# Delta rule's level steps: one row of an own tile's products behind each four small block products instead of a whole own tile behind each step

## The chip, the cores and the metric

The kernel runs on the 8 NeuronCores of one Trainium2 chip. The cores don't talk to each other: each computes 256 of the 2048 output tokens, and for that reads all tokens up to its own ones (tokens are shifted so that each core's own ones stand last). The time is device microseconds of the slowest core; the shown time is the median of three runs.

## The reference

One decoder block on x (1, 2048, 1024), float32: RMS norm, one input projection, branch A (a gated delta rule with 4 heads of 128), branch B (differential attention), gates, output projection, residual. What matters here is branch A, in its chunked form:

```python
k_beta = k * beta[..., None]
L = jnp.where(strict, jnp.einsum('bhnid,bhnjd->bhnij', k_beta, k) * decay, 0.0)
t_inv = lax.linalg.triangular_solve(eye + L, eye, left_side=True, lower=True, unit_diagonal=True)
u = jnp.einsum('bhnij,bhnje->bhnie', t_inv, v_beta)
w = jnp.einsum('bhnij,bhnjd->bhnid', t_inv, k_beta * jnp.exp(g)[..., None])
# then a scan over the chunks: v_new = u - w S;  S = S * exp(g_last) + k_decay^T v_new
```

Beside it a core needs, for its own 256 tokens only, other columns of `h @ w_in`: queries of branch A, the gates z_a and z_b, and the merge gates.

## The kernel before

The work around the change is `phase_chan_delta`. It first projects keys and values of all 2048 tokens (32 turns of 24 products each), and in step with them makes L for 16 chunks of 128 tokens and 4 heads: 64 units. The inverses of the units come in three stages: blocks of 32 by substitution on VectorE, then two levels of block products on TensorE.

The levels run twice, for two groups of 32 units (`levels(0)`, `levels(1)`), each with four steps: `level5_first`, `level5` (from blocks of 32 to blocks of 64: products of 32x32), `level6_first`, `level6` (from 64 to 128: products of 64x64). A step has two passes n of PK = 16 units m, with 2, 3, 1 and 1 products per unit. They are float32, and the trace shows each as two MATMUL records: 128, 192, 64 and 64 records per step. Behind a pass ScalarE copies its PSUM banks (T5; X and Y; T6; Y), and the same pass of the next step waits for these copies (s_t5c, s_y5c, s_t6c, s_y6c). Behind `levels(0)` the chain of states runs over chunks 0 to 7, behind `levels(1)` over 8 to 15 (`state(t)`).

**Own tiles** fill TensorE's time in this chain: 28 tiles x of 128 columns of `w_in` for the core's own tokens. A tile is KT = 8 rows c of three float32r products (high and low parts, `split3`) of 128x128 by 256 (260 for queries), that is 24 MATMUL records, into one of two banks of `ps_own`. Tiles 0 to 3 are queries, 4 to 11 the z gates, 12 to 27 the merge gates. Before its row 0, a tile waits for its weights' low half (s_wlo) and for the reader of the tile two before it, which frees the bank: VectorE's taps for a query (s_conv), ScalarE's activation for another tile (s_row). One tile stands ahead of the first step and one behind each step (group 0: 0, and 1 to 4; group 1: 13, and 14 to 17); in `state(t)` a tile stands in thirds between the chain's products.

What a tile waits for is made by `event(x)` on three queues, each in order. SP: stores, then the load of tile x+5's weights (512 KB, once the low half of tile x+2 is done). ScalarE: behind the copies of a step `event(x)` copies tile x out (for a query: `start_taps(x)`, `activate(x-1)`, `square(x-3)`), then makes the high half of tile x+3, which waits for that DMA. VectorE: for a query, three `add_taps` of x, then the low half of tile x+2. ScalarE runs event(0) behind the copies of level5_first, event(1) behind those of level5 and so on; in group 1 these are 13 to 16. VectorE's event(x) for a query waits for ScalarE's `start_taps(x)`.

Names in the trace: `cd_ps_own` is an own tile's bank, `kv_hi`, `kv_lo`, `h_hi`, `h_lo` are weights and activations in halves (tiles take turns in slots of both), `dl_psA` the banks of the levels and states, `dl_T` is T5, `early_left` holds Xc and Yc. Lines 58 to 60 are `split3`, 965 ScalarE's copy, 1125 the low half, 1149 the taps, 1250 VectorE's placing of blocks, 1004 the copy out of a gate row, 1440 and 1441 level5_first, 1452 to 1454 level5, 1466 level6_first, 1478 level6, 1507, 1523 and 1548 the chain's products, 1382 a query's or value's transpose.

Of the kernel before, what the change touches and what calls it, by code (L numbers as in the profile page):

```python
# [31 lines left out]
KT = D_MODEL // P  # L32
# [23 lines left out]
def split3(nc, out, w_hi, w_lo, x_hi, x_lo, first, last):  # L56

    nc.tensor.matmul(out, w_hi, x_hi, start=first, stop=False)  # L58
    nc.tensor.matmul(out, w_hi, x_lo, start=False, stop=False)  # L59
    return nc.tensor.matmul(out, w_lo, x_hi, start=False, stop=last)  # L60
# [458 lines left out]
def phase_chan_delta(nc, k, ins, h_hi, h_lo, release_h, w_in, key_bias, s):  # L519
# [24 lines left out]
    PER = PASSES // GROUPS  # L544
    OWN0 = Q - OT
    STREAMS = range(HEADS)
    PK = HEADS * Q
# [45 lines left out]
    CHUNK_TILE = {t: LEVEL_TILES + t if t < EARLY else 2 * LEVEL_TILES + t for t in range(TT)}  # L593
    LATE_TILES = range(2 * LEVEL_TILES + TT, OWN_TILES)
# [5 lines left out]
    with ExitStack() as ctx:  # L600
# [73 lines left out]
        s_t5, s_t5c, s_y5, s_y5c = sem("level5_first"), sem("level5_first_copied"), sem("level5"), sem("level5_copied")  # L674
        s_t6, s_t6c, s_y6, s_y6c = sem("level6_first"), sem("level6_first_copied"), sem("level6"), sem("level6_copied")
# [10 lines left out]
        def weights(p):  # L686
            slot = p % RING if p < KV_TILES else (p - KV_TILES) % W_RING
            return (kv_hi[:, slot], kv_lo[:, slot]) if slot < RING else (late_hi, late_lo)
# [664 lines left out]
        def _(pe):  # L1353
# [53 lines left out]
                    last = nc.tensor.matmul(b[:, q * P:(q + 1) * P], kt, kt, start=True, stop=True)  # L1407
                last.then_inc(s_g, 1)

            def own_tile(x, part=None):  # L1410
                p = KV_TILES + x
                lead = LEAD if x < QUERIES else 0
                out = ps_own[:, x % OWN_BANKS, 0:OWN + lead]
                t = slice(NB - OWN - lead, NB)
                hi, lo = weights(p)
                for c in range(KT) if part is None else (range(0, 3), range(3, 6), range(6, KT))[part]:
                    if c == 0:
                        pe.wait_ge(s_wlo, p + 1)
                        if x < OWN_BANKS:
                            pe.wait_ge(s_lt, UNITS)  # L1420
                        elif x - OWN_BANKS < QUERIES:
                            pe.wait_ge(s_conv, (KV_TURNS + x - OWN_BANKS + 1) * HALO)
                        else:
                            pe.wait_ge(s_row, x - OWN_BANKS - QUERIES + 1)
                    last = split3(nc, out, hi[:, c, :], lo[:, c, :], h_hi[TG - 1][:, c, t], h_lo[TG - 1][:, c, t], c == 0, c == KT - 1)
                if c == KT - 1:
                    last.then_inc(s_mm, 1)
                    if query(x - Q_TURN):
                        transpose(query(x - Q_TURN))

            def level5_first(n):
                j, g, k0 = level_bank(n), group(n), n % PER * PK
                if n % PER == 0:
                    pe.wait_ge(s_bout, 2 * g + 1)
                    pe.wait_ge(s_ltl, (g + 1) * PER * HEADS * 16)
                if n < PER:
                    pe.wait_ge(s_conv, (last_of(n + 2) + 1) * HALO)
                for m in range(PK):
                    c = slice(m * BLK, (m + 1) * BLK)
                    nc.tensor.matmul(psA[j][quad(1), c], LT[quad(0), k0 + m, quad(1)], Xc[quad(0), k0 + m, :], start=True, stop=True)  # L1440
                    last = nc.tensor.matmul(psA[j + 1][quad(3), c], LT[quad(2), k0 + m, quad(3)], Xc[quad(2), k0 + m, :], start=True, stop=True)
                last.then_inc(s_t5, 1)

            def level5(n):
                j, g, k0 = level_bank(n), group(n), n % PER * PK
                pe.wait_ge(s_t5c, n + 1)
                if n % PER == 0:
                    pe.wait_ge(s_bout, 2 * g + 2)
                for m in range(PK):
                    c = slice(m * BLK, (m + 1) * BLK)  # L1450
                    t, y = T5[quad(1), n % PER, c], Yc[quad(1), k0 + m, :]
                    nc.tensor.matmul(psA[j][quad(1), c], y, t, start=True, stop=True)
                    nc.tensor.matmul(psA[j + 1][quad(2), c], T5[quad(3), n % PER, c], Yc[quad(3), k0 + m, :], start=True, stop=True)
                    last = nc.tensor.matmul(psA[j][quad(0), c], t, y, start=True, stop=True)
                last.then_inc(s_y5, 1)

            def level6_first(n):
                j, k0 = level_bank(n), n % PER * PK
                g = group(n)
                pe.wait_ge(s_y5c, n + 1)  # L1460
                if n % PER == 0:
                    pe.wait_ge(s_place, 6 * g + 2)
                    pe.wait_ge(s_zero, 1)
                for m in range(PK):
                    c = slice(m % (PK // 2) * HALF, (m % (PK // 2) + 1) * HALF)
                    last = nc.tensor.matmul(psA[j + 2 * m // PK][highest, c], LT[lowest, k0 + m, highest], X[lowest, k0 + m, :], start=True, stop=True)
                last.then_inc(s_t6, 1)

            def level6(n):
                j, g, k0 = level_bank(n), group(n), n % PER * PK  # L1470
                pe.wait_ge(s_t6c, n + 1)
                if n % PER == 0:
                    pe.wait_ge(s_place, 6 * g + 4)
                    pe.wait_ge(s_zero, 1 + 3 * (g + 1))
                for m in range(PK):
                    f = slice(m * HALF, (m + 1) * HALF)
                    c = slice(m % (PK // 2) * HALF, (m % (PK // 2) + 1) * HALF)
                    last = nc.tensor.matmul(psA[j + 2 * m // PK][lowest, c], T6[highest, n % PER, f], Y[g][highest, k0 + m, highest], start=True, stop=True)
                last.then_inc(s_y6, 1)

            def levels(g):
                x = first_tile(g)
                own_tile(x)
                if g == 0:
                    transpose(kv(KV_TURNS - 2))
                for step in (level5_first, level5, level6_first, level6):
                    for n in passes(g):
                        step(n)
                    x += 1
                    own_tile(x)  # L1490
                    if g == 0 and x == 1:
                        transpose(kv(KV_TURNS - 1))

            def state(t):
                n, q = t // Q, t % Q
                g = group(n)
                for i in STREAMS:
# [7 lines left out]
                    if q == 0:  # L1505
                        pe.wait_ge(s_ktl[n], HEADS * 16)
                    nc.tensor.matmul(bankKS(i), KT_[n % 2][:, i, q, :], S[:, i], start=True, stop=True).then_inc(s_ks, 1)
                own_tile(CHUNK_TILE[t], 0)
                if t == LAST * Q + 1:
                    for i in range(2, HEADS):  # L1510
                        pe.wait_ge(s_qd, i + 1)
                        pe.wait_ge(s_qt, i - 1)
                        for j, src in enumerate((Qt, Qd)):
                            for c in range(OT):
                                f = (j * OT + c) * P
                                last = nc.tensor.transpose(bankQ(i)[:, f:f + P], src[:, i, c, :], k.ident[:, :])
                        last.then_inc(s_tq, 1)
                for i in STREAMS:
# [2 lines left out]
                        pe.wait_ge(s_place, 6 * (g + 1))  # L1521
                    pe.wait_ge(s_r, t * HEADS + i + 1)
                    nc.tensor.matmul(bankV(i), Y[g][:, at(t, i), :], V[n % 2][:, i, q, :], start=True, stop=True).then_inc(s_pv, 1)
                own_tile(CHUNK_TILE[t], 1)
                if t == LAST * Q:
                    pe.wait_ge(s_out, KV_TURNS + QUERIES)
                    for i in range(2):
                        pe.wait_ge(s_qd, i + 1)
                        for j, src in enumerate((Qt, Qd)):
                            for c in range(OT):  # L1530
                                f = (j * OT + c) * P
                                last = nc.tensor.transpose(bankQ(i)[:, f:f + P], src[:, i, c, :], k.ident[:, :])
                        last.then_inc(s_tq, 1)
                for i in STREAMS:
                    pe.wait_ge(s_vn, t * HEADS + i + 1)
                    if own(t):
                        c = t - TT + OT
                        pe.wait_ge(s_at, HEADS)
                        nc.tensor.matmul(bankO(t, i), QT[:, i, 1, c, :], S[:, i], start=True, stop=False)
                        last = nc.tensor.matmul(bankO(t, i), AT[:, i, c, :], vn[:, i], start=False, stop=True)  # L1540
# [5 lines left out]
                        pe.wait_ge(s_kd, i + 1)  # L1546
                    if t < TT - 1:
                        nc.tensor.matmul(bankS(i), K[n % 2][:, i, q, :], vn[:, i], start=True, stop=True).then_inc(s_ps, 1)
                own_tile(CHUNK_TILE[t], 2)
                if t == LAST * Q + 1:  # L1550
                    for i in STREAMS:
                        pe.wait_ge(s_qt, HEADS)
                        for c in range(OT):
                            last = nc.tensor.matmul(bankAQK(i)[:, c * P:(c + 1) * P], KT_[LAST % 2][:, i, OWN0 + c, :], QT[:, i, 0, c, :], start=True, stop=True)
                        last.then_inc(s_aqk, 1)

            for u in range(KV_TURNS):
# [3 lines left out]
                if 0 <= u - KEY_LAG < UNITS:  # L1561
                    gram(u - KEY_LAG)
            levels(0)
            for t in range(EARLY):
                state(t)
# [3 lines left out]
                state(t)  # L1569
            for x in LATE_TILES[:-1]:  # L1570
                own_tile(x)
            own_tile(LATE_TILES[-1], 0)
            own_tile(LATE_TILES[-1], 1)
            for i in STREAMS:
                pe.wait_ge(s_on, i + 1)
                for c in range(OT):
                    last = nc.tensor.transpose(psA[i][:, c * P:(c + 1) * P], on[:, i, c, :], k.ident[:, :])
                last.then_inc(s_to, 1)
            own_tile(LATE_TILES[-1], 2)


class Steps:
# [734 lines left out]
```

## Time and profile before

| | before |
|---|---|
| median of 3 runs | 847.05 us (845.52 to 850.63) |
| profiled execution, its time | 844.3 us |
| span of its slowest core (6) | 842.6 us (others 824.6 to 837.3) |
| TensorE products busy | 757.7 us, 90% |
| TensorE weight loads busy | 658.9 us, 78% |
| VectorE busy | 515.0 us, 61% |
| ScalarE busy | 386.3 us, 46% |
| GpSimd busy | 150.9 us, 18% |
| mean granted TensorE clock, core 6 | 0.957 |

The span runs from the first to the last instruction of a core; the execution's time has some 1.7 us around it. Products overlap in TensorE's pipeline, so "busy" says that a product was in flight. The distance from one start to the next is the pace; a row's own duration is longer. The granted clock is 1.00 at 2.4 GHz and 0.50 at 1.2 GHz.

### The profile page before, as it was taken

Reading aid. Unit: us, or ns where it says so; the run is one execution under the profiler, and the core shown is the slowest. Engines: PE = TensorE matmul, PEld = TensorE weight load, DVE = VectorE, ACT = ScalarE, POOL = GpSimd, SP = SyncE. Lnnn points to the kernel's source line nnn. Section 1 sums busy time; section 2 is a strip of 40 time slices with the busy share of each in tenths; the row PEclk is TensorE's granted clock in tenths of the full one; section 3 lists DMA queues with packets and bytes.
Section 4 is the critical chain, followed back from the end, with each engine's and each line's share of the span. In section 5 each row is a group of like instructions: output and inputs, shape, how many; then the busy total and the mean of one; then the engine's idle time right before and its main releaser. Section 6 shows DMA issues by size and latency. Waiting matters only on the chain. (4 is left out here: it accounts for less than half of the span.)

```text
span 842.6 us, 14355 instructions; the slowest of 8 cores (824.6 to 842.6 us)
## 1 busy us (share of the span) xinstructions
PE 757.7 (90%) x5490; PEld 658.9 (78%) x5490; DVE 515.0 (61%) x1088; ACT 386.3 (46%) x790; POOL 150.9 (18%) x154
## 2 busy tenths in 40 slices
PE   4899999999849999999999987897899869997778
PEld 3899997888738888877788887897899736776766
DVE  3555543433532766699998883773155559999651
ACT  4655541321322677867322253443544457775530
POOL 1100002642210433435000300100101200001320
PEclk9999999999978999999999999899899969999899
DMA  7644324232344345344324689669989363162351
GB/s 197 205 128 122 103 39 138 75 100 76 92 112 97 82 124 147 110 119 134 95 80 125 174 213 235 197 168 239 274 204 235 105 169 102 51 220 95 125 175 51
DMA packets 156633, 116.51 MB, mean 138 GB/s; under 512 B 24722, under 2 KB 134290, under 8 KB 156562
## 3 DMA queue, kind: packets, MB, share of 16 engines
q1 hardware_dynamic: 156564, 115.59, 49.9%
q8 instruction: 44, 0.72, 0.4%
q14 instruction: 25, 0.20, 0.1%
HBM read 79.38 MB, written 35.13 MB: 136 GB/s over the span
## 5 line engine op out<-in xcount | busy, mean ns | idle before, releaser
L58 PE MATMUL ap_ps<-ap_w_hi,h_hi 128*128 128x260 f32 (+1 forms) x400 | 133.4, 334 | 6.9 <-DVE ap_w_lo L385 5.3
L60 PE MATMUL ap_ps<-ap_w_hi,h_lo 128*128 128x260 f32 (+1 forms) x400 | 130.6, 326 | 0.0
L59 PE MATMUL ap_ps<-ap_w_lo,h_hi 128*128 128x260 f32 (+1 forms) x400 | 130.1, 325 | 0.0
L58 PE MATMUL cd_ps<-h_hi,kv_hi 128*128 128x512 f32 x256 | 106.6, 416 | 8.4 <-DVEq L1275 8.4
L60 PE MATMUL cd_ps<-h_hi,kv_lo 128*128 128x512 f32 x256 | 102.9, 402 | 0.0
L59 PE MATMUL cd_ps<-h_lo,kv_hi 128*128 128x512 f32 x256 | 102.6, 401 | 0.0
L58 PEld LDWEIGHTS ap_ps<-ap_w_hi,h_hi 128*128 128x128 f32 x400 | 76.3, 191 | 13.6 <-DVE ap_w_lo L385 6.0
L1149 DVE SCALAR_TENSOR_TENSOR cd_acc<-cd_ps,taps,cd_acc 128x512 f32<-128x512 f32 (+2 forms) x96 | 71.8, 748 | 24.6 <-ACT cd_acc L965 22.2
L60 PEld LDWEIGHTS ap_ps<-ap_w_hi,h_lo 128*128 128x128 f32 x400 | 76.4, 191 | 6.4
L59 PEld LDWEIGHTS ap_ps<-ap_w_lo,h_hi 128*128 128x128 f32 x400 | 76.5, 191 | 5.9
L58 PEld LDWEIGHTS cd_ps<-h_hi,kv_hi 128*128 128x128 f32 x256 | 49.8, 195 | 17.7 <-DVEq L1275 8.6
L986 ACT ACTIVATE cd_silu<-cd_acc 128x512 f32<-128x512 f32 (+1 forms) x36 | 21.9, 608 | 81.4 <-DVE cd_acc L1149 81.4
L60 PEld LDWEIGHTS cd_ps<-h_hi,kv_lo 128*128 128x128 f32 x256 | 49.6, 194 | 11.0
L59 PEld LDWEIGHTS cd_ps<-h_lo,kv_hi 128*128 128x128 f32 x256 | 49.9, 195 | 9.3
L58 PE MATMUL cd_ps_own<-h_hi,kv_hi 128*128 128x256 f32 (+1 forms) x152 | 47.4, 312 | 1.6 <-DVE kv_lo L1125 1.6
L873 POOL TENSOR_TENSOR cd_rs<-cd_ss,minus_half 128x4 f32<-128x4 f32 (+1 forms) x20 | 19.9, 993 | 154.9 <-DVE cd_ss L1160 115.0
L364 ACT ACTIVATE early_left<-ap_ps 128x512 f32<-128x512 f32 x18 | 10.7, 596 | 79.6 <-PE ap_ps L60 76.5
L300 POOL TENSOR_TENSOR ap_rs<-ap_ss,minus_half 128x8 f32<-128x8 f32 x18 | 29.5, 1638 | 96.9 <-DVE ap_ss L445 96.9
L1125 DVE TENSOR_TENSOR kv_lo<-w_stage,kv_hi 128x1024 fp32r<-128x1024 f32 x29 | 35.3, 1216 | 18.6 <-ACT kv_hi L965 18.6
L409 DVE SCALAR_TENSOR_TENSOR h_lo<-ap_psT,norm_w_sb,h_hi 128x128 fp32r<-128x128 f32 x128 | 34.5, 342 | 17.8 <-ACT h_hi L336 17.8
L1838 ACT ACTIVATE at_E<-at_psS,at_negm 128x512 f32<-128x512 f32 (+1 forms) x64 | 42.5, 671 | 4.9 <-DVE at_negm L1896 4.6
L60 PE MATMUL cd_ps_own<-h_hi,kv_lo 128*128 128x256 f32 (+1 forms) x152 | 43.7, 287 | 0.0
(283 smaller groups left out, 1811.6 us busy)
## 6 DMA issues: line engine op xcount, KB each, us to landing
w_stage<-in_w_in SPq DMA_DIRECT2D x52, 512.0 KB, 8.0
early_left<-in_x SPq DMA_DIRECT2D x16, 512.0 KB, 4.7
k_s<-early_left SPq DMA_DIRECT2D x32, 256.0 KB, 2.8
a_s<-cd_out_t SPq DMA_DIRECT2D x32, 256.0 KB, 2.9
early_keys<-k_s SPq DMA_DIRECT2D x24, 256.0 KB, 7.1
v_s<-ap_v_out SPq DMA_DIRECT2D x16, 256.0 KB, 2.5
kt_s<-cd_KT_u SPq DMA_DIRECT2D x16, 256.0 KB, 2.2
lt_s<-cd_LT_u SPq DMA_DIRECT2D x16, 256.0 KB, 2.4
```

Source lines behind the costliest of these rows:

```text
L58: nc.tensor.matmul(out, w_hi, x_hi, start=first, stop=False)
L59: nc.tensor.matmul(out, w_hi, x_lo, start=False, stop=False)
L60: return nc.tensor.matmul(out, w_lo, x_hi, start=False, stop=last)
L300: nc.gpsimd.tensor_tensor(rs[:, m % 2], ss[:, m % 2], k.minus_half[:, 0:2 * HEADS], ALU.pow).then_inc(s_rs, 1)
L364: nc.scalar.activation(sq[:, m % 2], ps[:, n % RING, :], ACT.Square).then_inc(s_sq, 1)
L409: last = nc.vector.scalar_tensor_tensor(h_lo[t // HQ][:, c, t % HQ * P:(t % HQ + 1) * P], psT[:, b, i * P:(i + 1) * P], k.norm_w[:, c:c + ...
L873: nc.gpsimd.tensor_tensor(rs[:, m % 2, 0:b], ss[:, m % 2, 0:b], k.minus_half[:, 0:b], ALU.pow).then_inc(s_rs, 1)
L986: nc.scalar.activation(silu[:, v % 2, 0:turn.width], acc[:, v % 2, 0:turn.width], ACT.Silu).then_inc(s_silu, 1)
L1125: nc.vector.tensor_tensor(lo, w_raw[:, p % RAW], hi.bitcast(F32), ALU.subtract).then_inc(s_wlo, 1)
L1149: nc.vector.scalar_tensor_tensor(part, bank(turn, back, start), tap(back), part, ALU.mult, ALU.add).then_inc(s_conv, 1)
L1838: nc.scalar.activation(E[:, b % EBUF, comp, c * NB:c * NB + width(b, c)], psS[:, x % S_RING, comp, 0:width(b, c)], ACT.Exp, bias=negm[:, b ...
```

## The change

`levels` no longer issues a whole own tile behind each step. It hands the tile's number to the step, and behind m = 3, 7, 11 and 15 of each of the two passes the step issues one row of that tile (three products); the eight rows are done behind the last unit of the second pass. The semaphore that tells ScalarE of a pass's end is raised at m = 15, ahead of the row that stands there. The tile ahead of the first step stays whole, and the thirds in `state` stay as they are (written with a range of rows now). No instruction is added or removed, and the other engines' programs are unchanged.

```diff
+            BESIDE = PER * PK // KT          # 4
+            def beside(x, n, m):
+                if m % BESIDE == BESIDE - 1:
+                    c = (n % PER * PK + m) // BESIDE
+                    own_tile(x, range(c, c + 1))
+
-            def own_tile(x, part=None):
+            def own_tile(x, rows=range(KT)):
...
-                for c in range(KT) if part is None else (range(0, 3), range(3, 6), range(6, KT))[part]:
+                for c in rows:
                     if c == 0:
                         pe.wait_ge(s_wlo, p + 1)
...
-            def level6_first(n):
+            def level6_first(n, x):
...
                 for m in range(PK):
                     c = slice(m % (PK // 2) * HALF, (m % (PK // 2) + 1) * HALF)
                     last = nc.tensor.matmul(psA[j + 2 * m // PK][highest, c], LT[lowest, k0 + m, highest], X[lowest, k0 + m, :], start=True, stop=True)
-                last.then_inc(s_t6, 1)
+                    if m == PK - 1:
+                        last.then_inc(s_t6, 1)
+                    beside(x, n, m)
...
                 for step in (level5_first, level5, level6_first, level6):
+                    x += 1
                     for n in passes(g):
-                        step(n)
-                    x += 1
-                    own_tile(x)
+                        step(n, x)
                     if g == 0 and x == 1:
                         transpose(kv(KV_TURNS - 1))
```

The other three steps are changed as `level6_first` is.

## Rows read from the trace of the kernel before

**Rows 1.** The page: busy us, share of the span and instructions of each engine.
```profile
PE 757.7 (90%) x5490; PEld 658.9 (78%) x5490; DVE 515.0 (61%) x1088; ACT 386.3 (46%) x790; POOL 150.9 (18%) x154
```

**Rows 2.** Timeline, TensorE, core 6: start, us, line, count; [idle before it and its releaser].
```profile
489.95 0.39 PE L58 MATMUL cd_ps_own<-h_hi,kv_hi 128*128 128x260 f32 x1 [0.85 <-DVE kv_lo L1125]
497.30 0.21 PE L1453 MATMUL dl_psA<-early_left,dl_T 32*32 32x32 f32 x1 [2.15 <-issue]
519.67 0.39 PE L58 MATMUL cd_ps_own<-h_hi 128*128 128x256 f32 x1 [1.87 <-DVE h_lo L1125]
527.49 2.08 PE L1548 MATMUL dl_psA<-dl_vn,dl_K 128*128 128x128 f32 x8 [4.54 <-ACT dl_vn L965]
586.74 0.25 PE L1452 MATMUL dl_psA<-dl_T,early_left 32*32 32x32 f32 x1 [4.35 <-ACT dl_T L965]
593.02 0.21 PE L1452 MATMUL dl_psA<-dl_T,early_left 32*32 32x32 f32 x1 [2.83 <-issue]
```

**Rows 3.** Timeline, TensorE, core 4, level5 of group 1.
```profile
581.28 0.21 PE L1452 MATMUL dl_psA<-dl_T,early_left 32*32 32x32 f32 x1 [5.20 <-issue]
```

**Rows 4.** Windows, core 6: length, busy us (records) by engine, PEclk, DMA share, GB/s.
```profile
486.89:489.10 2.21, 2.21 (x129) 2.10 (x128) 2.11 (x7) 2.17 (x4) 0.00 (x0) 1.00 1.07 297
493.44:498.07 4.63, 2.48 (x194) 2.30 (x193) 4.41 (x9) 2.10 (x4) 0.00 (x0) 0.97 0.46 126
498.07:502.54 4.47, 4.47 (x27) 4.33 (x25) 2.54 (x5) 2.43 (x5) 0.00 (x0) 0.65 0.94 232
506.41:509.37 2.96, 2.96 (x26) 2.96 (x25) 0.81 (x2) 2.36 (x6) 0.00 (x0) 1.00 0.76 152
```

**Rows 5.** Timeline, TensorE, core 6: end of level5_first, start of tile 14.
```profile
579.13 0.19 PE L1441 MATMUL dl_psA<-early_left,dl_LT 32*32 32x32 f32 x1
579.25 0.39 PE L58 MATMUL cd_ps_own<-h_hi 128*128 128x256 f32 x1
579.47 0.28 PE L59 MATMUL cd_ps_own<-h_lo,h_hi 128*128 128x256 f32 x1
```

**Rows 6.** Timeline, TensorE, core 6: tile 16 to level6, and level6 to tile 17.
```profile
604.67 0.28 PE L60 MATMUL cd_ps_own<-h_hi,kv_lo 128*128 128x256 f32 x1
604.88 0.50 PE L1478 MATMUL dl_psA<-cd_Y,dl_X 64*64 64x64 f32 x5
...
607.32 1.50 PE L1478 MATMUL dl_psA<-cd_Y,dl_X 64*64 64x64 f32 x23
608.75 0.39 PE L58 MATMUL cd_ps_own<-h_hi 128*128 128x256 f32 x1
608.97 0.28 PE L59 MATMUL cd_ps_own<-h_lo,h_hi 128*128 128x256 f32 x1
```

**Rows 7.** Timeline, TensorE, core 6: full-size products of a chunk, then own products.
```profile
613.70 1.05 PE L1523 MATMUL dl_psA<-dl_V,cd_Y 128*128 128x128 f32 x8
614.51 0.36 PE L58 MATMUL cd_ps_own<-h_hi,kv_hi 128*128 128x256 f32 x1
614.71 0.28 PE L59 MATMUL cd_ps_own<-h_lo,kv_hi 128*128 128x256 f32 x1
```

**Rows 8.** Timeline, ScalarE, core 6: copies of level5 and level6_first, waits, gate row 13.
```profile
498.78 1.19 ACT L965 ACTIVATE dl_Y<-dl_psA 32x512 f32<-32x512 f32 x2
...
505.94 2.05 ACT L965 ACTIVATE dl_X<-dl_psA 64x512 f32<-64x512 f32 x4
...
526.13 1.06 ACT L965 ACTIVATE kv_hi<-w_stage 128x1024 fp32r<-128x1024 f32 x1 [9.16 <-DMA w_stage<-in_w_in]
...
587.92 0.38 ACT L1004 ACTIVATE w_stage<-cd_ps_own 128x256 f32<-128x256 f32 x1
```

**Rows 9.** Timeline, VectorE, core 6: taps of query 1, low halves of tiles 3 and 4.
```profile
500.36 1.52 DVE L1149 SCALAR_TENSOR_TENSOR cd_acc<-cd_ps_own,taps,cd_acc 128x256 f32<-128x256 f32 x3 [1.86 <-ACT cd_acc L965]
501.80 1.22 DVE L1125 TENSOR_TENSOR kv_lo<-w_stage,kv_hi 128x1024 fp32r<-128x1024 f32 x1
...
509.96 1.22 DVE L1125 TENSOR_TENSOR kv_lo<-w_stage,kv_hi 128x1024 fp32r<-128x1024 f32 x1
```

More of the change, by code:

```diff
@@ L1408, in gram @@
                 last.then_inc(s_g, 1)
-            def own_tile(x, part=None):
+            THIRDS = (range(0, 3), range(3, 6), range(6, KT))
+            BESIDE = PER * PK // KT
[4 more added lines that the diff above has]
+            def own_tile(x, rows=range(KT)):
                 p = KV_TILES + x
@@ L1429, in own_tile, with level5_first @@
                         transpose(query(x - Q_TURN))
-            def level5_first(n):
+            def level5_first(n, x):
                 j, g, k0 = level_bank(n), group(n), n % PER * PK
@@ L1441, in level5_first, with level5 @@
                     last = nc.tensor.matmul(psA[j + 1][quad(3), c], LT[quad(2), k0 + m, quad(3)], Xc[quad(2), k0 + m, :], start=True, stop=True)
-                last.then_inc(s_t5, 1)
-            def level5(n):
+                    if m == PK - 1:
+                        last.then_inc(s_t5, 1)
+                    beside(x, n, m)
+            def level5(n, x):
                 j, g, k0 = level_bank(n), group(n), n % PER * PK
@@ L1454, in level5 @@
                     last = nc.tensor.matmul(psA[j][quad(0), c], t, y, start=True, stop=True)
-                last.then_inc(s_y5, 1)
-            def level6_first(n):
+                    if m == PK - 1:
+                        last.then_inc(s_y5, 1)
+                    beside(x, n, m)
+            def level6_first(n, x):
                 j, k0 = level_bank(n), n % PER * PK
@@ L1466, in level6_first, with level6 @@
                     last = nc.tensor.matmul(psA[j + 2 * m // PK][highest, c], LT[lowest, k0 + m, highest], X[lowest, k0 + m, :], start=True, stop=True)
-                last.then_inc(s_t6, 1)
-            def level6(n):
+                    if m == PK - 1:
+                        last.then_inc(s_t6, 1)
+                    beside(x, n, m)
+            def level6(n, x):
                 j, g, k0 = level_bank(n), group(n), n % PER * PK
@@ L1478, in level6 @@
                     last = nc.tensor.matmul(psA[j + 2 * m // PK][lowest, c], T6[highest, n % PER, f], Y[g][highest, k0 + m, highest], start=True, stop=True)
-                last.then_inc(s_y6, 1)
+                    if m == PK - 1:
+                        last.then_inc(s_y6, 1)
+                    beside(x, n, m)
             def levels(g):
@@ L1507, in state @@
                     nc.tensor.matmul(bankKS(i), KT_[n % 2][:, i, q, :], S[:, i], start=True, stop=True).then_inc(s_ks, 1)
-                own_tile(CHUNK_TILE[t], 0)
+                own_tile(CHUNK_TILE[t], THIRDS[0])
                 if t == LAST * Q + 1:
@@ L1523, in state @@
                     nc.tensor.matmul(bankV(i), Y[g][:, at(t, i), :], V[n % 2][:, i, q, :], start=True, stop=True).then_inc(s_pv, 1)
-                own_tile(CHUNK_TILE[t], 1)
+                own_tile(CHUNK_TILE[t], THIRDS[1])
                 if t == LAST * Q:
@@ L1548, in state @@
                         nc.tensor.matmul(bankS(i), K[n % 2][:, i, q, :], vn[:, i], start=True, stop=True).then_inc(s_ps, 1)
-                own_tile(CHUNK_TILE[t], 2)
+                own_tile(CHUNK_TILE[t], THIRDS[2])
                 if t == LAST * Q + 1:
@@ L1571, in _ @@
                 own_tile(x)
-            own_tile(LATE_TILES[-1], 0)
-            own_tile(LATE_TILES[-1], 1)
+            own_tile(LATE_TILES[-1], THIRDS[0])
+            own_tile(LATE_TILES[-1], THIRDS[1])
             for i in STREAMS:
@@ L1578, in _ @@
                 last.then_inc(s_to, 1)
-            own_tile(LATE_TILES[-1], 2)
+            own_tile(LATE_TILES[-1], THIRDS[2])
 class Steps:
```

## The prediction

> **What bounds the kernel now.** I read the page first: TensorE is busy 90% of the span, every other engine at most 61% outside weight loads [rows 1]. Then the gaps in TensorE's timeline over the changed stretch, because work that is only reordered on a nearly full engine can pay only through its idle time. Group 0's level steps with the first chunk take 486.9 to 527.5 us [rows 2, 4]; group 1's end with the own tile that starts at 608.75, so at 611.7 [rows 4, 6], and began 2.05 before 579.13, at 577.1 [rows 4, 5]. The gaps are few [rows 2]: 0.85 us for tile 1's low weights, 2.15 inside level5 with the releaser "issue" (nothing the profile shows), 1.87 for tile 5's low weights, 4.54 in chunk 0 for ScalarE's copies, and in group 1 4.35 for the T5 copies and 2.83 "issue", again inside level5. Core 4 has 5.20 us at that same instruction [rows 3]. Third, the clock: after the 2.15 us gap the next own tile took 4.47 us at granted clock 0.65 (partly 1.2 GHz), against 2.96 us at 1.00 (2.4 GHz) [rows 4], so such a gap costs another 1.5. Last, single issues where TensorE goes from block products to an own tile and back [rows 5 to 7], and the copies behind each step [rows 8, 9]. I use core 6, the slowest. A delay there should reach the end nearly whole: the loads and phases behind it wait for these engines' own progress, not for a fixed time.
>
> **The change, part by part.** No instruction, DMA or semaphore is added. Per step (two passes of 16 units m) the own tile's 8 rows of three products stand behind m = 3, 7, 11, 15 of each pass, where all 24 stood behind the second pass. SP, POOL, ScalarE and VectorE keep their order.
>
> *Form changes.* Before, a step went from block products to own products and back once; now 8 times: 7 more pairs in each of 8 steps, 56. Price of a pair, level6: own product to block product 0.21 instead of 0.12 (+0.09), the first of the five block products starts late (four intervals in 0.28 against 0.06 each, +0.05); the last block product starts 608.60 (607.32 + 1.50 - 0.22), the own one 0.15 later against 0.06 (+0.09), and its successor follows at 0.22 against 0.12 (+0.10): 0.33 [rows 6]. Level5_first: 0.12 against 0.02 and 0.22 against 0.12, and with the same 0.09 to 0.11 the other way 0.30 or so [rows 5]. The other bound is 0: with full-size products on both sides the last of eight starts at 614.48, the own one 0.03 later, its successor 0.20 later, 0.23 together as without a change of kind [rows 7]. I take 0.32, since the changed steps use the small forms: 56 x 0.32 = 17.9 us if none is hidden. A cycle of four units and a row then takes 0.26 + 0.67 = 0.93 in level5_first (128 products in about 2.05 us), 0.32 + 0.70 = 1.02 in level5 (2.48 busy for 192), 0.46 + 0.70 = 1.16 in level6_first and level6 [rows 4]. The Trainium skill (TensorEngine Tiling (Array Packing), Key Properties) says that a change of tiling mode drains TensorE. By that rule the cost falls at every one of the 56 pairs and the bound of 0 is out; the trace agrees in that only the pairs that change size pay.
>
> *Waits moved forward.* Row 0 of an own tile waits for its weights' low half, and for its bank's reader. Those waits stood behind the step; now they stand behind four units, and 28 units of the step, and ScalarE's copies of it, queue behind them. While queries run (tiles 0 to 3) the weights of tile x+2 come behind a chain: ScalarE's copies of the step, its first tap of query x, VectorE's three taps (1.5), the subtraction (1.2). After level5 it ran from the last block product (about 497.9) to 503.0, 5.1 us [rows 8, 9]; from the end of ScalarE's T6 copies (508.0) to 511.2, 3.2 us. Before, an own tile (2.96) and the next step (3.9) covered it; now only 0.7 of a last row and 0.46 does.
>
> Group 0, times on core 6: level5_first starts 486.9, four units 0.3, waits to 489.95 as before; rest 0.55 + 7 x 0.93 = 7.1, to 497.0, transposes 0.5: level5 starts 497.5 (was 493.4). Tile 2's bank waits for query 0's taps: copies 1.4, tap 0.5, taps 1.5 behind 496.4, so 499.9; then 0.55 + 7 x 1.02 = 7.7, to 507.6 (was 498.1). Level6_first: its row 0 waits for 506.9 + 5.1 = 512.0, then 0.55 + 7 x 1.16 = 8.7, to 520.7. Level6: row 0 waits for 520.0 + copies 1.2 + 3.2 = 524.4, ends 533.1. Chunk 0: block products end 532.4, copies 1.2, then 3.2: tile 5 starts 536.8 (was 519.7). Two thirds of a tile and eight products, 3.1 us, lead to the product that stood behind the 4.54 us wait: 539.9 against 527.5. That wait hung on a weight DMA (ScalarE waits until 526.1 [rows 8]) and is gone, which gives back 4.5: **+12.4**.
>
> Group 1: level5_first's 7.4 us end at 584.5, still before the T5 copies release TensorE (586.74 [rows 2]): hidden. Tile 15's row 0 waits for its bank's reader, ScalarE's row at 587.9 to 588.3 [rows 8]; 7.7 more and about 1.9 for half clock give 597.9, as before (604.88 less a tile and a step), since the issue gap is taken up by the slower pace. Level6_first: row 0 waits for 597.2 + copies 2.0 + row 0.4 = 599.6, + 8.7 = 608.3. Level6: 607.6 + 1.2 + 0.4 = 609.2, + 8.7 = 617.9; the chunk waits for the copies behind 617.2, to 618.4, against 611.7: **+6.7**. Here no own tile covers the last copies any more.
>
> *Clock.* Group 0 has waits of 2.7, 1.9, 3.7, 3.1 and about 2.3 us where before one gap of 2.15 brought half clock. Bounds: none more (0), or four more at 1.5 (6.0). I take three, nearest to the row with 2.15: **+4.5**.
>
> *Issue gaps.* They stand after a fixed number of block products, 140 in group 0, 181 in group 1 [rows 2], so I read them as instructions arriving too slowly for the 0.013 us pace. Spreading should shorten them, by 2.15 and 2.83 with their clock; this is in the walk above. The Trainium skill (Runtime: NRT & Kernel Launch, Instruction fetch mechanics) has the instructions refilled in blocks of 256 and the fetch mostly hidden. By it this gain would be nothing; the trace disagrees, with 2.15, 2.83 and 5.20 us.
>
> Sum: 12.4 + 6.7 + 4.5 = 23.6 on the profiled execution's 844.3: 867.9. That execution lies 2.75 below the median of 847.05, so on the median's scale 870.6. Cores with another wait at chunk 0 may set the end; I predict 869.
>
> **Rivals.** (1) It gains: switching costs nothing and weights are there when asked for. Issue gaps 2.15 + 2.83 and half clock 1.5 + 1.5 go: 847 - 8 = 839. For it speaks that the gaps are real and sit in level5; against it every row of a form change. It decides if a pair costs under about 0.05 and the weights chain takes under 1.2 us; it took 5.1. Chance 0.05. (2) Form changes are free, the waits real. The same walk without 2.24 per step has level5 end at 502.8, level6_first at 513.9, level6 at 524.3, tile 5 start at 528.3, and the product behind it at 531.4, +3.9; group 1 ends with its copies at 612.8, +1.1; clock 0 to 4.5: 852 to 856.5, middle 854, about at the bound. For it [rows 7], against it [rows 5, 6]. Chance 0.10. (3) Form changes cost, waits are mostly covered: six unhidden steps x 2.24 = 13.4, less gap and clock of group 0 (3.6), + 0.7 for the uncovered last copies: 857.5. Chance 0.12. (4) As forecast: 866 to 872 by the clock's bounds, 860 to 880 with what each core's weight loads and gaps differ (2.83 here, 5.20 on core 4). Chance 0.70. The rest, 0.03, is above 880.
>
> **How the numbers follow.** 869 is case 4. From 854 to 880 the range leaves out case 1, half of case 2 and the rest, 0.13. A measurement of this kernel tells about 1% (8.5 us) from no change. Faster by over 1%, below 838.6: case 1, 0.05, its 839 lying just at the bound. Within 1%: most of case 2 and a little of 3, 0.11. Slower: cases 3 and 4 and the rest, 0.84.
>
> **What would show it.** In TensorE's timeline of the changed kernel: three own products, then 8, 16 or 24 block products, with 0.21 to, 0.12 to 0.15 back and 0.22 inside; a level6 step 9.3 us long, not 6.9. Waits of 2 to 4 us on VectorE's low weights in front of the first own row in level6_first and level6 of group 0, a wait on VectorE's taps in level5; no 4.5 us wait in chunk 0; 1 to 2 us waits on ScalarE's rows in group 1. The issue gap of group 0 is gone, that of group 1 short. Wrong if alternation issues at the paces of unbroken runs, if row 0 finds its weights ready, or if level6 in group 1 is still under 8 us.

## The result, and the profile after

| | before | changed |
|---|---|---|
| median | 848.84 us (4 runs) | 896.72 us (4 runs) |
| ratio, with its 95% interval | | 1.0587 (1.0524 to 1.065) |
| span, slowest core | 842.6 us (core 6) | 895.6 us (core 3) |
| core 6: span, mean granted clock | 842.6 us, 0.957 | 891.8 us, 0.914 |
| all cores, granted clock | 0.957 to 0.975 | 0.906 to 0.921 |

The change costs 5.9%, about 49 us. The forecast was 869 with 854 to 880: the sign was right, and the size, 20 to 22 us, was less than half of what came. In some executions the cores of one die run at a lower granted clock and take longer, as in one of the changed kernel's four (941.5 us), and the ratios here leave such runs out.

The page of the changed kernel (its slowest core, 3) shows the place at once. The row of TensorE's clock, in 40 slices of 22.4 us, has its lowest digits where the level steps are, from 493 to 560 us and from 605 to 672 us:

```profile
PE 811.9 (91%) x5490; PEld 695.1 (78%) x5490; DVE 515.8 (58%) x1088; ACT 387.7 (43%) x790; POOL 150.1 (17%) x154
...
PEclk9899999999879999999998555997569988999899
```

TensorE is as busy as in [rows 1] by its share, with the same number of instructions, and yet 54 us more busy (core 3 here, core 6 there). Nothing was added and idle time didn't grow (83.7 us, against 84.9): the same products stay longer.

The windows of core 6 (length, busy us and records by engine, then granted clock, DMA share, GB/s). The first four are the steps of group 0, the last four level5, level6_first and level6 of group 1 and the start of chunk 8:

```profile
482.70:498.67 15.97, 12.47 (x157) 10.07 (x156) 9.55 (x17) 5.25 (x9) 0.00 (x0) 0.64 0.79 220
498.67:511.99 13.32, 12.26 (x218) 9.86 (x217) 2.54 (x5) 3.53 (x7) 0.00 (x0) 0.50 0.74 162
511.99:531.38 19.39, 16.44 (x92) 13.49 (x91) 4.26 (x10) 4.87 (x10) 0.00 (x0) 0.50 0.49 137
531.38:549.57 18.19, 16.25 (x92) 13.46 (x91) 3.81 (x10) 3.80 (x8) 0.00 (x0) 0.50 0.11 29
...
612.05:625.47 13.42, 12.12 (x218) 9.66 (x217) 1.23 (x1) 4.64 (x9) 2.22 (x4) 0.55 1.02 246
625.47:641.62 16.15, 15.88 (x89) 13.10 (x89) 1.22 (x1) 4.08 (x8) 0.10 (x1) 0.50 0.86 188
641.62:657.80 16.18, 15.91 (x89) 13.13 (x89) 1.23 (x1) 3.81 (x8) 0.00 (x0) 0.50 0.40 73
657.80:665.00 7.20, 7.20 (x49) 7.20 (x50) 3.66 (x9) 3.48 (x8) 0.00 (x0) 0.76 0.29 54
```

Before, a level6 step with its tile took 6.8 to 7.1 us at clock 1.00. The same view of the kernel before, for the block products of level6 of group 1 alone:

```profile
604.88:608.75 3.87, 3.87 (x66) 3.80 (x65) 0.73 (x1) 1.07 (x2) 0.00 (x0) 1.00 0.99 248
```

Now such a step takes 16.2 us in group 1 on core 6, with no wait longer than 0.27 us, at 0.50, that is 1.2 GHz. Only in the chunk behind does the clock come back (0.76 as a mean).

TensorE's timeline, core 6, at full clock (level5_first of group 1) and at half clock (level6_first of group 1):

```profile
608.38 0.21 PE L1448 MATMUL dl_psA<-early_left,dl_LT 32*32 32x32 f32 x1
...
608.63 0.19 PE L1449 MATMUL dl_psA<-early_left,dl_LT 32*32 32x32 f32 x1
608.75 0.39 PE L58 MATMUL cd_ps_own<-h_hi 128*128 128x256 f32 x1
608.97 0.28 PE L59 MATMUL cd_ps_own<-h_lo,h_hi 128*128 128x256 f32 x1
609.09 0.28 PE L60 MATMUL cd_ps_own<-h_hi,h_lo 128*128 128x256 f32 x1
609.30 0.21 PE L1448 MATMUL dl_psA<-early_left,dl_LT 32*32 32x32 f32 x1
...
635.68 1.11 PE L1478 MATMUL dl_psA<-dl_X,dl_LT 64*64 64x64 f32 x8
636.72 0.58 PE L58 MATMUL cd_ps_own<-h_hi,kv_hi 128*128 128x256 f32 x1
637.10 0.41 PE L59 MATMUL cd_ps_own<-h_lo,kv_hi 128*128 128x256 f32 x1
637.32 0.41 PE L60 MATMUL cd_ps_own<-h_hi,kv_lo 128*128 128x256 f32 x1
637.66 0.37 PE L1478 MATMUL dl_psA<-dl_X,dl_LT 64*64 64x64 f32 x1
```

The first cycle takes 609.30 - 608.38 = 0.92 us (forecast 0.93), with 0.12, 0.22, 0.12 and 0.21 between starts, the prices of [rows 5, 6]. The level6 cycle takes 637.66 - 635.68 = 1.98 us where 1.16 was forecast: the same pattern at half clock.

The waits in front of row 0 are there too, in the timeline of core 6, five in group 0 and one in level5 of group 1:

```profile
486.63 0.39 PE L58 MATMUL cd_ps_own<-h_hi,kv_hi 128*128 128x260 f32 x1 [3.50 <-DVE kv_lo L1125]
500.38 0.56 PE L58 MATMUL cd_ps_own<-h_hi 128*128 128x260 f32 x1 [1.06 <-DVE cd_acc L1149]
516.05 0.59 PE L58 MATMUL cd_ps_own<-h_hi,kv_hi 128*128 128x260 f32 x1 [2.95 <-DVE kv_lo L1125]
534.43 0.58 PE L58 MATMUL cd_ps_own<-h_hi,kv_hi 128*128 128x256 f32 x1 [1.94 <-DVE kv_lo L1125]
553.09 0.39 PE L58 MATMUL cd_ps_own<-h_hi 128*128 128x256 f32 x1 [1.48 <-DVE h_lo L1125]
613.36 0.47 PE L58 MATMUL cd_ps_own<-h_hi,kv_hi 128*128 128x256 f32 x1 [0.86 <-ACT w_stage L1004]
```

The wait of 4.54 us in chunk 0 is gone. In group 1 half clock begins within 1 us of the wait of 0.86 us on six of the eight cores, after level5_first had alternated at 1.00 for 7.3 us. A wait of 0.85 us in level5_first of the kernel before [rows 2] had left the clock at 1.00.

Of the issue gap of 2.83 us in level5 of group 1 0.43 is left on core 6, but there level5 runs at half clock. On cores 4 and 5, where it ran at 1.00 throughout, gaps are left, 2.29 and 1.47 us:

```profile
622.75 0.21 PE L1462 MATMUL dl_psA<-dl_T,early_left 32*32 32x32 f32 x1 [2.29 <-issue]
619.76 0.21 PE L1462 MATMUL dl_psA<-dl_T,early_left 32*32 32x32 f32 x1 [1.47 <-issue]
```

Behind them these two cores lost the clock as well, for nearly all of both level6 steps.

### The profile page after: what moved, and what is told of

Read it like the earlier page. It is cut to its first block and busy times, and to the rows that moved or that the text cites. A ratio compares the mean times of both kernels' runs of the same rounds, so it can differ in the third digit from the quotient of the medians.

```text
span 895.6 us, 14355 instructions; the slowest of 8 cores (885.6 to 895.6 us)
## 1 busy us (share of the span) xinstructions
PE 811.9 (91%) x5490; PEld 695.1 (78%) x5490; DVE 515.8 (58%) x1088; ACT 387.7 (43%) x790; POOL 150.1 (17%) x154
## 5 line engine op out<-in xcount | busy, mean ns | idle before, releaser
L58 PE MATMUL cd_ps<-h_hi,kv_hi 128*128 128x512 f32 x256 | 104.8, 409 | 8.9 <-DVEq L1275 8.9
L58 PEld LDWEIGHTS ap_ps<-ap_w_hi,h_hi 128*128 128x128 f32 x400 | 76.6, 192 | 13.5 <-DVE ap_w_lo L385 5.5
L58 PE MATMUL cd_ps_own<-h_hi,kv_hi 128*128 128x256 f32 (+1 forms) x152 | 58.2, 383 | 10.3 <-DVE kv_lo L1125 9.2
L60 PE MATMUL cd_ps_own<-h_hi,kv_lo 128*128 128x256 f32 (+1 forms) x152 | 48.5, 319 | 0.0
L59 PE MATMUL cd_ps_own<-h_lo,kv_hi 128*128 128x256 f32 (+1 forms) x152 | 48.5, 319 | 0.0
```

## Experiments

Theory A: alternation of small and full-size products lowers the clock by itself. Theory B: the long waits moved forward lower it. The variants are made from the changed kernel with a table of visits per step and group (a visit is a stop at the own tile; 1 is the order before, 8 the changed one):

```diff
-            BESIDE = PER * PK // KT
             def beside(x, n, m):
-                if m % BESIDE == BESIDE - 1:
-                    c = (n % PER * PK + m) // BESIDE
-                    own_tile(x, range(c, c + 1))
+                visits = VISITS[group(n)][x - first_tile(group(n)) - 1]
+                units, rows = PER * PK // visits, KT // visits
+                m += n % PER * PK
+                if m % units == units - 1:
+                    c = m // units * rows
+                    own_tile(x, range(c, c + rows))
```

### The waits alone

`row_ready(x)` holds the waits that stood in front of `own_tile`'s row 0.

```diff
+            VISITS = ((1, 1, 1, 1), (1, 1, 1, 1))
                 m += n % PER * PK
+                if m == PER * PK // KT - 1:
+                    row_ready(x)
```

> The order before, but the waits of an own tile's row 0 stand behind the fourth unit of the step, with no product there; products of the tile stay in one piece behind the step. Theory A: it costs only the waits themselves, some 3 to 9 us in all, with half clock for single stretches of 3 to 7 us. Theory B: the granted clock stays at 0.50 through most of group 0's steps as in the changed kernel, and the time rises by 15 us or more.

Measured: ratio 1.0018 (0.9988 to 1.0047). The windows of group 0's four steps on core 6:

```profile
482.10:494.30 12.20, 8.71 (x160) 8.37 (x159) 10.86 (x20) 6.16 (x9) 0.00 (x0) 0.72 0.81 217
494.30:500.60 6.30, 5.37 (x217) 5.10 (x216) 1.88 (x4) 4.19 (x8) 0.00 (x0) 1.00 0.90 226
500.60:513.80 13.20, 11.92 (x91) 11.53 (x90) 7.07 (x18) 4.94 (x8) 0.00 (x0) 0.61 0.82 197
513.80:520.90 7.10, 7.10 (x92) 6.99 (x91) 1.84 (x6) 3.08 (x7) 0.00 (x0) 1.00 0.97 252
```

The clock falls behind a wait (0.72, 0.61) and is back at 1.00 a step later. Group 0's steps get some 8 us longer, 36 to 41 us over the cores against 29 to 32, but the wait behind them in chunk 0 takes most of it up. Theory B falls as the cause of the 49 us: the waits without the alternation cost next to nothing at the end.

### Group 1 alone, and its level6 steps alone

Visits ((1, 1, 1, 1), (8, 8, 8, 8)):

> Group 1's four steps as changed (8 visits of one row each), group 0 as before. Theory A: changing between small block products and own products every four units keeps TensorE at 1.2 GHz by itself, with only short waits moved forward. Then group 1 takes about 49 us from its first block product to chunk 8, as in the changed kernel, against 34.6 before: +15 us, about 862, granted clock 0.50 from level5 on. Theory B: the clock falls only where long waits (3.5, 2.9, 1.9 us) were moved forward, as in group 0. Then group 1 without such waits costs what full clock makes of it, 7 us, about 854, with level6 cycles of 1.16 us.

Measured: ratio 1.0235 (1.0165 to 1.0306), +20 us, where theory A had 15 and theory B 7. Level6_first and level6 take 16.2 us each at 0.50 on seven cores. On core 5 level5 ran at 1.00 throughout, level6_first began so too and then fell, in the middle of the alternation: the longest wait before that was 1.10 us.

Visits ((1, 1, 1, 1), (1, 1, 8, 8)):

> Only level6_first and level6 of group 1 alternate (8 visits), all else as before. The own tile ahead of them runs whole and ends at 2.4 GHz in the kernel before. Theory A: the clock falls a few us into the alternation, cycles become 1.98 us, the two steps take some 30 us and not 13.8: +16, about 863. Theory B: 9.3 us per step at full clock, +5 to +6, about 853.

Measured: ratio 1.0078 (1.0043 to 1.0112), +6.6 us. Here the level6 steps alternate exactly as in e1, behind a whole own tile. The windows of level6_first and level6 on core 6, first two of e1, then two of e2:

```profile
590.20:606.40 16.20, 15.93 (x90) 13.15 (x89) 1.23 (x1) 4.13 (x8) 0.00 (x0) 0.50 0.70 187
606.40:622.60 16.20, 15.93 (x90) 13.15 (x89) 1.23 (x1) 3.83 (x9) 0.00 (x0) 0.50 0.34 74
...
586.30:595.60 9.30, 9.30 (x89) 7.71 (x88) 0.00 (x0) 1.48 (x3) 0.00 (x0) 0.99 0.90 200
595.60:606.10 10.50, 9.38 (x89) 7.62 (x88) 1.22 (x1) 4.19 (x9) 0.00 (x0) 1.00 0.52 146
```

Level6_first takes 9.2 to 9.5 us on all eight cores, at 0.97 or more, its cycle on core 6 1.15 us. Level6 takes 10.5 at 1.00 with the wait for the copies on six cores, and 16.1 to 16.2 on the other two, where the clock fell on the way. So theory A in its strict form falls as well: alternation can hold full clock for 20 us. On six cores the same two steps take some 12.5 us less than in e1, on the other two some 6.7 less, and the difference is what stood ahead of them. Each core had a wait of 0.51 us at level6's first own row; two lost the clock about then and six didn't. This gave theory C: the clock is lost through a gap, now and then a short one, and alternation doesn't bring it back.

### A whole tile in one piece

Visits ((1, 1, 1, 1), (8, 8, 1, 8)):

> Group 1 as in e1 (8 visits), but tile 16, that of level6_first, stands whole behind its step again; level6 alternates. Theory C: while the two kinds alternate, TensorE can hold 2.4 GHz for some steps but doesn't come back to it once it was lost, and what brings it back is a whole own tile in one piece. Then level6_first runs at half clock (block products 7 us), tile 16 ends at full clock, level6 takes 9.3 to 10.5 us and not 16.2 on most cores: about 10 us less than e1, 850 to 854. Theory A (alternation forces 1.2 GHz within a few us): level6 at 16.2 us again, only level6_first is shorter: 856 to 860.

Measured: ratio 1.0086 (1.0053 to 1.0119). Group 1's steps in windows (level5, level6_first, level6), core 6:

```profile
580.90:593.20 12.30, 11.44 (x217) 9.22 (x216) 1.22 (x1) 4.62 (x9) 2.32 (x4) 0.58 0.98 259
593.20:604.70 11.50, 11.50 (x90) 11.22 (x89) 2.45 (x2) 5.67 (x10) 0.00 (x0) 0.56 1.00 250
604.70:614.70 10.00, 9.34 (x90) 7.69 (x89) 0.00 (x0) 2.27 (x5) 0.00 (x0) 1.00 0.52 124
```

Level6_first (second row) runs at 0.50 until its whole tile; level6 behind it alternates at 1.00, 10.0 us on all eight cores where e1 had 16.2. On three cores half clock returned right behind level6, for 3.4 us. Putting 24 products back in one piece gives 1.5% back. That is theory C's case, and not A's.

### Alternation behind long waits

Visits ((1, 1, 8, 8), (1, 1, 1, 1)):

> Only level6_first and level6 of group 0 alternate (8 visits). Here row 0 of tiles 3 and 4 waits for VectorE's chain (3 to 4 us at full clock), which group 1's tiles don't. Theory C (a gap takes the clock, alternation doesn't bring it back): full clock up to the wait, then 0.50 to the end of level6 on all cores; the two steps take 33 to 38 us and not 14.2, of which some 5 are given back where chunk 0 no longer waits: +14 to +19, 857 to 862. If the clock came back between rows as it does in the order before: 12 to 13 us per step, +7, about 850.

Measured: ratio 1.0183 (1.0151 to 1.0216). The timeline and the windows of level5, level6_first and level6 of group 0, core 6:

```profile
499.24 0.39 PE L58 MATMUL cd_ps_own<-h_hi,kv_hi 128*128 128x260 f32 x1 [1.90 <-DVE kv_lo L1125]
...
500.40 0.58 PE L58 MATMUL cd_ps_own<-h_hi,kv_hi 128*128 128x260 f32 x1
500.77 0.42 PE L59 MATMUL cd_ps_own<-h_lo,kv_hi 128*128 128x260 f32 x1
```

```profile
491.10:496.70 5.60, 5.39 (x217) 5.10 (x217) 3.45 (x8) 5.14 (x9) 0.00 (x0) 1.00 0.55 155
496.70:513.80 17.10, 15.20 (x92) 12.44 (x92) 4.09 (x10) 3.55 (x7) 0.00 (x0) 0.61 0.90 214
513.80:532.00 18.20, 16.27 (x92) 13.47 (x91) 3.81 (x10) 3.81 (x8) 0.00 (x0) 0.50 0.55 143
```

Level6 takes 18.2 us at half clock. A wait of 1.90 us is followed a us later by half clock (0.37 from a row's first product to its second, and not 0.22), and it stays so to the end of the alternation, for 34 to 41 us in one piece on every core. In e3 the same kind of wait cost 3.4 to 10.2 us of half clock. So the wait comes ahead of the fall, and the alternation keeps the clock down.

### How often the forms alternate

Four visits of two rows, all steps:

> Both groups, 4 visits of two rows each per step (behind each eight units) in place of 8 of one row. Theory A: less often changed; if the clock depends on how much of a cycle is lost to the change of form, it stays full for part or all of the stages: between 858 (24 pairs at 0.32 us = 7.7, and the waits 3 to 6) and 880 (half clock throughout). Theory B: the waits are as long as in the changed kernel, so half clock in group 0 as there: 875 or more.

Measured: ratio 1.0354 (1.0315 to 1.0392), half clock in most of level6_first and all of level6 on every core, 13.8 us per level6 step of group 1. In group 0 two cores had the clock back for a while, in level5, while they alternated: pieces of six products can do it now and then.

Two visits of four rows (half a tile behind each pass):

> Both groups, 2 visits of four rows (half a tile behind each pass). One more pair per step, 8 x 0.32 = 2.6 us; waits for row 0 stand behind 16 units. Theory A and C both: four rows in one piece take 1.5 us, enough that the clock comes back after a gap on most cores; between 843 and 852. If a piece that short doesn't bring it back: level6 steps at half clock, 860 or more.

Measured: ratio 1.005 (1.0013 to 1.0086). Cores differ: on core 1 of group 1 level6_first and level6 take 7.4 and 7.2 us at 0.98 and 1.00, on core 5 12.9 and 12.7 at 0.50. Pieces of 12 products bring the clock back on most cores and not on all. It doesn't beat the kernel before.

Level5_first and level6_first with 8 visits, level5 and level6 with 1, in both groups:

> Both groups: level5_first and level6_first with 8 visits, level5 and level6 with the whole tile behind. Half of the changed kernel's form changes (28 more pairs) and half of its alternating steps. If the cost goes by steps alone it is half of the changed kernel's, 24 to 27 us, about 869. Theory C: the whole tiles bring the clock back twice per group, level5 and level6 end at full clock and only level6_first of group 0 runs all through at half: +10 to +16, 853 to 858.

Measured: ratio 1.016 (1.0091 to 1.0228). Half of the form changes bring about a quarter of the cost. Level6_first takes 9.2 to 9.5 us at 0.98 to 1.00 in both groups, the step behind it 6.8 to 7.1 at 1.00. Here my own aside missed: I had level6_first of group 0 at half clock throughout, but behind level5's whole tile, which also leaves VectorE time for the weights, it held 1.00.

### The form of the small products

As e2, with full-size block products in group 1's level6 steps. This leaves out the level6 products of that group, so the time of these steps is compared, not the output. The edit is shown for level6_first; it holds for group 1 alone, and level6 is changed likewise.

```diff
-last = nc.tensor.matmul(psA[j + 2 * m // PK][highest, c], LT[lowest, k0 + m, highest], X[lowest, k0 + m, :], start=True, stop=True)
+last = nc.tensor.matmul(psA[j + 2 * m // PK][:, c], k.ident[:, :], X[:, k0 + m, :], start=True, stop=True)
```

> As e2 (only level6_first and level6 of group 1 alternate, 8 visits), but their 64 block products are full-size products (the 128x128 identity times 64 columns) in place of 64x64 ones; this leaves out the level6 products of group 1, the times of all else stay. If the change of form is what costs 0.33 us a pair, the distances of a cycle become 0.12 and 0.03 to 0.12 with 0.20 inside, as between chunk products and own products, and a step takes about 7 us and not 9.2; granted clock 1.00 on all cores. If any alternation costs it, the steps take 9.2 to 9.5 as in e2.

Measured: ratio 1.0082 (1.0045 to 1.0119). TensorE's timeline, core 4, level6_first:

```profile
590.32 0.36 PE L58 MATMUL cd_ps_own<-h_hi,kv_hi 128*128 128x256 f32 x1
590.52 0.28 PE L59 MATMUL cd_ps_own<-h_lo,kv_hi 128*128 128x256 f32 x1
590.64 0.28 PE L60 MATMUL cd_ps_own<-h_hi,kv_lo 128*128 128x256 f32 x1
590.76 1.00 PE L1482 MATMUL dl_psA<-dl_X,ident 128*128 128x64 f32 x8
591.57 0.36 PE L58 MATMUL cd_ps_own<-h_hi,kv_hi 128*128 128x256 f32 x1
```

A cycle takes 591.57 - 590.32 = 1.25 us for eight block products at 0.11 and three own ones at 0.12, sum 1.24: the pair costs nothing. So the 0.33 us hang on the change of size. A step takes 10.0 us, not the 7 I expected: I had kept the pace of 0.06, but a full-size product with 64 columns goes at 0.11. Through both steps (21.5 us) the mean clock was 0.99 to 1.00 on every core. In e2 it was 0.98 to 1.00 on six of eight cores, so with one trace of each this doesn't show that full-size products hold the clock better. Nor would it tell whether that is due to the form not changing or to more of the array being at work in these products. At the end nothing is won over e2 (1.0082 against 1.0078).

### Does spreading shorten the issue gap

Two visits in level5 of group 1 alone:

> Only level5 of group 1 with 2 visits, all else as before. The issue gap inside level5 (2.8 to 5.4 us on most cores before) should be shorter by the half tile of 1.5 us that now stands ahead of it, less 0.3 for the pair: -1 to -2 us, 839 to 841; if the gap doesn't shrink, 0 to +1. It tells whether spreading the instructions gives back what the issue gap costs.

Measured: no ratio, since only one of its four runs counts, at 846.7 us against 837 to 848.5 of the kernel before. So this experiment is read from its trace alone. The gaps are still there, here core 4:

```profile
578.59 0.18 PE L1467 MATMUL dl_psA<-early_left,dl_T 32*32 32x32 f32 x1 [1.45 <-issue]
586.80 0.25 PE L1465 MATMUL dl_psA<-dl_T,early_left 32*32 32x32 f32 x1 [3.73 <-issue]
```

Together 5.2 us, as the 5.20 of [rows 3]. Level5 takes 11.0 to 13.8 us as before (11.2 to 13.5), and on four cores the next step begins at half clock and takes 11.2 to 12.4. Half a tile ahead of the gap gives nothing that the trace shows, and with half a tile less behind it the clock came back later on these four. No version that beats both kernels came out of this.

## Why the prediction was right or wrong

**Price of a form change: right.** 0.33 us a pair and cycles of 0.93 and 1.16 were forecast; 0.92 (changed kernel) and 1.15 (e2, full clock) came. Level5's cycle was forecast at 1.02; on cores 4 and 5, which ran it at full clock, it took 0.93. The bound of 0 belonged to equal sizes only (e6). The Trainium skill (TensorEngine Tiling (Array Packing), Key Properties) puts the drain on a change of mode; e2 and e6 agree in where the cost falls, 0.33 against 0.

**Waits moved forward: right by place, a little large in sum.** The forecast was 2.7, 1.9, 3.7, 3.1 and 2.3 us; 3.50, 1.06, 2.95, 1.94 and 1.48 came, 2.8 us less in all. The last four are shorter, as they would be if the slow rows cover more of the chain behind them. In group 1 waits of 1 to 2 us on ScalarE's rows were forecast, and 0.86 and 0.27 came. The 4.54 us of chunk 0 were taken up as forecast. That such waits alone cost nearly nothing at the end (e3) was in the walk only in part.

**Issue gaps: right only in part.** On core 6 0.43 us was left of 2.83, but at half clock, where products are slower. Where level5 ran at full clock, on cores 4 and 5, 2.29 and 1.47 us were left; before, core 4 had 5.20 there. In e8 a coarser spread gives nothing. The reading that the gaps stand at fixed places in the row of instructions has more for it than the prediction showed. On five cores of the kernel before, level5 of group 1 has two gaps, and each time exactly 128 products and 128 weight loads lie between them, as here on core 7 (gaps that end at 580.21 and 586.13):

```profile
580.20:586.12 5.92, 1.54 (x128) 1.46 (x128) 0.60 (x1) 1.76 (x3) 0.00 (x0) 0.90 0.99 263
```

That TensorE waits there for instructions is argued from this, not shown by a run.

**The clock: this step failed.** I took "three more" stretches of half clock at 1.5 us, **+4.5**, with 6.0 as the upper bound, and 1.9 in group 1. The rows it rested on [rows 4] showed a clock that comes back within one own tile of 24 products in one piece, which was just what the change took away. In its place stand 64.9 us of half clock in group 0 and 47.8 in group 1 on core 6 (from the windows above and those behind them: twice the share by which the clock is below 1.00, times the length). The cycles give the price: level5_first 7 x (1.52 - 0.93), level5 8 x (1.52 - 1.02) and 16 x (1.98 - 1.16) give 21.2 us in group 0, and 7 x 0.50 + 16 x 0.82 = 16.6 in group 1, 37.8 in all, where the sum had 6.4. The difference of 31.4 is the error of this step. Against it stand the waits that came shorter, 2.8 us in group 0 and by an estimate some 4 in group 1, where TensorE no longer waited for the T5 copies (2.2 in the forecast's walk) and waited less in front of row 0. That leaves 24 to 25 us; the span of core 6 grew by 49.2 (842.6 to 891.8) against 23.6 in the sum, so 25.6 were missing.

Of the rivals none was it. Case 4 had the three parts (form changes, waits, clock), but for the clock it counted falls and took for granted that each ends as before. My range ended at 880, 8 us above what the clock's bound allowed. The bound was drawn as a number of stretches of a length seen before; nothing in the trace of before bounded the length of a stretch once the whole tiles are gone. It even had a longer one, which the rows left out: 10.2 us on core 6, from 586.4 us in level5 of group 1 into tile 15.

**Shown and not shown.** Shown: the long half clock stands where the alternation stands (changed kernel, e1, e4, e9), waits alone don't keep it down (e3), a whole tile behind it ends it (e5, e10), and small forms beside full-size ones cost 0.33 us a pair (e2, e6). Not shown is what takes the clock. Each fall inside the alternation of single rows came during a wait or within some 2.5 us behind one, of 0.51 to 3.5 us; but 0.51 us left six cores at 1.00 (e2), and no run alternates without any wait. The Trainium skill (TensorE: Matmul & The Clock Gate, What's actually happening) says that the throttled clock is the default and that activity releases it. The runs agree in kind, as whole tiles brought the clock back; yet TensorE had a product in flight for 98% of the level6 steps of group 1 (15.88 of 16.15 us) at a granted clock of 0.50. What in the alternation keeps the clock down, the small products or the time lost at each change of form, stays open.

## What to carry to other kernels

Products in unbroken blocks do two jobs: they are work, and they bring TensorE's clock back after each gap. Before a reordering cuts them into small pieces, ask which block ends each stretch of half clock now, and price the case that none does: the whole stage at 1.2 GHz, not a few more stretches. Keep products of different array sizes in long runs, 0.3 us per round trip between 64x64 or 32x32 and 128x128 here, and put an own tile's first wait where its whole chain is covered.

## What was unexpected of the hardware

- In the changed kernel half clock lasted 34 to 72 us in one piece, with a product in flight for 85 to 98% of each step shown at 0.50 to 0.55; the longest such stretch in these steps before was 10.2 us.
- Alternation at full clock held it for 20 us on six of eight cores (e2). Where it had fallen for longer than a first cycle, the alternation of single rows never brought it back, on any core of the changed kernel, e1, e5 or e9. What came before decides, though not alone.
- Eight block products cost no more beside own ones than among themselves once they are full-size: 0.88 + 0.36 = 1.24 us, and the cycle took 1.25 (e6).
- After a wait of 0.86 us in the alternation the clock fell on six of eight cores, where a wait of 0.85 us in the order before left it at 1.00 on core 6.
